# One run for the products of values with turned probabilities of both head groups, and a third place for the turned probabilities

## The chip, the cores and the metric

The kernel runs on one core of one Trainium2 chip. The metric is the device time of one execution in microseconds. Before the change the median of three runs was 742.1 us (741.59 to 742.56). TensorE does matrix products and transposes (PE; its weight loads are PEld), VectorE (DVE), ScalarE (ACT) and GpSimd (POOL) work on elements, SyncE (SP) issues the DMAs.

## What is computed

One layer of a decoder over 512 tokens of 1024 values. Normalized input is projected; two attention mixers run beside each other, and a gated sum of both is added to the input, followed by a squared-ReLU MLP.

```python
proj = rms_norm(x, g_mix) @ w_in
o_a = dsa_mixer(...)   # 8 heads of 64, one shared key and value per token; a token sees its 128 best keys
o_b = nsa_mixer(...)   # 8 heads in 2 groups of 4, a key and a value per group:
                       #   g0 * compressed + g1 * selected + g2 * window
merged = sigmoid(gate_a) * (o_a @ w_up_a) + sigmoid(gate_b) * (o_b @ w_up_b)
x = x + merged @ w_out
x = x + square(relu(rms_norm(x, g_mlp) @ w_ff1)) @ w_ff2

# every branch of both mixers, per token tile and head:
p = softmax(where(valid, q @ k.T * scale - slope * distance, -inf))
o = p @ v
```

## The kernel before

All arithmetic is in float32. Weight products are split into high and low parts, three products each (lines 2143 to 2145). The weights come as panels of up to 512 KB through four slots; ScalarE rounds a panel to its high part (line 1056), GpSimd (line 1020) or VectorE takes the difference as its low part, and the slot is loaded anew when the last product with it is done.

The attention stage, some 98 to 331 us, works in units. A unit is one head of one token tile (128 tokens) of one branch: three branches (selected, window, DSA) times four token tiles times eight heads make 96 units, in that order. Token tile tt (0 to 3) looks back on tt + 1 blocks of 128 keys. One unit goes through four engines: TensorE makes the scores (lines 2312, 2317, 2318), VectorE adds the distance term and takes the row's extreme (lines 1687, 1695), ScalarE takes the exponential and its sum (line 1243), TensorE turns the probabilities block by block (line 2151, psum<-ident,prob), and ScalarE, in the DSA branch VectorE for every other unit, copies them out of PSUM into the tensor probT (lines 1056 and 1715). Four units of one token tile and branch are a group n = u // 4, which shares its values. When a group's four units lie in probT, TensorE multiplies the values with them (lines 2323 to 2346, the product itself in line 2340): tt + 1 key blocks times two products of 64 output columns, each of which shows as two records. The two groups of a token tile share one PSUM bank, and the odd one ends the bank's work; VectorE's step "close" then scales it into the output.

The order on every engine comes from one list, `script` (lines 175 to 320), which each engine reads for its own kinds of steps, so every engine takes its steps strictly in that order. At unit u the list has the scores of u, the turning of u - 3, the exponential of u, then steps tied to units by the tables `early` and `late` (among them the compressed branch: cmpS, cmp_soft, cmp_norm, cmpPT, cmpO; the spread factors inv and fac; the queries of the DSA branch, qaT and qa_low), top-k rounds of the DSA branch on VectorE (lines 1704, 1705), and as many products with weight panels as the hand-written table FILL says. The products of values stand last in a unit: group n can run at unit 4n + 7 or later (lines 295 to 302). For token tiles 0 and 1 the even group waits for its odd partner and both run at the odd one's unit. For token tiles 2 and 3 each group runs at its own unit, four units apart.

probT has two places (line 547); a place holds four key blocks of four heads, so that tiles 0 and 1 fit two groups into one. `wait_probT_free` (line 784) lets a copy into probT wait until the group that held the place has been multiplied. `wait_pv` (line 768) counts even groups by a semaphore of their own and odd ones by the full bank.

PSUM has eight banks: a ring of two for scores, two for turned probabilities, two for weight tiles, and two for outputs. The last ring also serves the transposes of the compressed branch, of the factors and of the queries (lines 368 to 371): the bank is chosen by the unit, and of two steps with one bank the second waits in `open_bank` (line 2132) until the first one's result was taken out.

Of the kernel before, what the change touches and what calls it, by code (L numbers as in the profile page):

```python
# [11 lines left out]
P = 128  # L12
# [11 lines left out]
G = H // KH  # L24
# [3 lines left out]
TT, KT = S // P, D // P  # L28
# [95 lines left out]
def hybrid_layer(nc, xT, x, panels_w, gains_w, small_w, phi1_w, out):  # L124
# [5 lines left out]

    panels = panel_list()
    size = [k * n for _, _, k, _, n in panels]
    assert max(size) == SLOT
    start_of = [P * sum(size[:p]) for p in range(len(panels))]
# [8 lines left out]
    p = 4 * len(PROJ)  # L143

    def gate_tiles(m, p):
        tiles.extend(("gate", m, i, p + i, KT, 0) for i in range(KT))
        return p + KT

    p = gate_tiles(1, p)
# [3 lines left out]
    p = gate_tiles(0, p)  # L153
# [23 lines left out]
    def step(*what):  # L177
        script.append(what)

    atoms = [(t, k) for t, tile in enumerate(tiles) for k in range(tile[4])]  # L180
    UP_A_ATOM = min(i for i, (t, _) in enumerate(atoms) if t == tile_at[("up", 0, 0)])
    next_atom = 0

# [14 lines left out]
    def round_next():  # L198
        step("round", *parts[0])
        half_split.append(parts.pop(0))  # L200
# [36 lines left out]
    def fill(n, until=UP_A_ATOM, now=None):  # L237
        nonlocal next_atom
        for _ in range(min(n, until - next_atom)):
            t, k = atoms[next_atom]  # L240
            next_atom += 1
            while parts and parts[0][0] <= last_panel[t]:
                round_next()
            while half_split and half_split[0][0] <= last_panel[t]:
                step("split", *half_split.pop(0))
            if now is None and k % 2:
                if half_split:
                    step("split", *half_split.pop(0))
                if parts:
                    round_next()  # L250
            step("tile", t, k)
            what, m, i = tiles[t][:3]
            done = k == tiles[t][4] - 1
            if what == "qa" and done:
                at_unit(now + 1, "qa_sum", m, i)
                qa_done[m, i] = now
            if what == "up" and done:
                if now is None:
                    step("mix", t)
                else:  # L260
                    at_unit(now + 1, "mix", t)
            if done and (t + 1 == len(tiles) or tiles[t + 1][3] != tiles[t][3]):
                split_until(last_panel[t] + AHEAD)
# [4 lines left out]
    for u in range(NU + PV_LAG):  # L268
        br, tt = min(u // (TT * H), 2), u // H % TT
        ready = len(half_split)  # L270
        if u < NU:
            step("qk", u)
        if 0 <= u - T_LAG < NU:
            step("pT", u - T_LAG)
        if u < NU:
            step("exp", u)
        if u >= TAKEN_AT and (u - TAKEN_AT) % H == 0:
            step("close", (u - TAKEN_AT) // H)
        for what in early.pop(u, []):
            step(*what)  # L280
        for _ in range(ready):
            step("split", *half_split.pop(0))
        if parts:
            round_next()
        for _ in range(TOPK_ROUNDS[u // H][u % H] if u < NU else 0):
            step("topk", *rounds.pop(0))
        n = FILL[u // H][u % H]
        fill(n - 1, now=u)
        for what in late.pop(u, []):
            unit_of_step[what] = u  # L290
            step(*what)
        if u == SIGMOID_B:
            step("sigmoid", 1)
        fill(min(n, 1), now=u)
        if u >= PV_LAG and (u - PV_LAG) % G == G - 1:
            n = (u - PV_LAG) // G

            if n // 2 % TT > 1:
                step("pv", n)
            elif n % 2:  # L300
                step("pv", n - 1)
                step("pv", n)
    step("close", NU // H - 1)
# [25 lines left out]
    assert SINGLE % SLOTS == 0  # L329
    NSTEPS = PAIRS + len(STEPS)  # L330
    opens = [quad == QUADS[0] for _, quad in STEPS]
    closes = [quad == QUADS[-1] for _, quad in STEPS]
    U_AT = len(QUADS) + 1
# [96 lines left out]
    with ExitStack() as ctx:  # L430
# [7 lines left out]
        def place(name, shape, at, dt=F32):  # L438
            assert name not in names
            names.add(name)  # L440
            return nc.alloc_sbuf_tensor_at(name, shape, dt, offset=base + at)

        K = 1024
# [60 lines left out]
        Z = small + 4 * K  # L504
# [39 lines left out]
        probs = [place(f"prob{i}", [P, S], Z + k * K) for i, k in enumerate((100, 102, 120, 122))]  # L544


        probT = place("probT", [P, 2, TT, G, P], Z + 104 * K)
        fac = place("fac", [P, 4, P], Z + 55 * K)
        square = place("square", [P, TT * H * DH], Z + 100 * K)
        square_late = place("square_late", [P, S], Z + 65 * K)  # L550
# [217 lines left out]
        def wait_pv(eng, n):  # L768
            if n % 2:
                wait_full(eng, ("O", n // 2))  # L770
            else:
                eng.wait_ge(pv_done, n // 2 + 1)

        def probT_of(u):

            _, tt, h = units[u]
            place, j0 = probT_place(u // G)
            return probT[:, place, j0:j0 + tt + 1, h % G % 2 * 2 + h % G // 2, :]

        def probT_place(n):  # L780
            tt = n // 2 % TT
            return (tt, n % 2 * 2) if tt <= 1 else (n % 2, 0)

        def wait_probT_free(eng, u):

            n = u // G
            before = n - (2, 3, 3, 4, 3, 2, 2, 2)[n % 8]
            if before >= 0:
                wait_pv(eng, before)

# [261 lines left out]
        def _(se):  # L1052
# [184 lines left out]
            for kind, *a in script:  # L1237
# [8 lines left out]
                elif kind == "pT" and drains_probT(a[0]) == "scalar":  # L1246
                    u, = a
                    w = (units[u][1] + 1) * P
                    ps = wait_full(se, ("PT", u))
                    wait_probT_free(se, u)  # L1250
                    drained(copy(probT_of(u), ps[:, 0:w].rearrange("p (j t) -> p j t", t=P)), ("PT", u))
                elif kind == "fac":
                    ti, = a
# [219 lines left out]
        def _(ve):  # L1473
# [202 lines left out]
            for kind, *a in script:  # L1676
# [33 lines left out]
                elif kind == "pT" and drains_probT(a[0]) == "vector":  # L1710
                    u, = a
                    w = (units[u][1] + 1) * P
                    ps = wait_full(ve, ("PT", u))
                    wait_probT_free(ve, u)
                    drained(nc.vector.tensor_copy(probT_of(u), ps[:, 0:w].rearrange("p (j t) -> p j t", t=P)),
                            ("PT", u))
                elif kind == "kc_copy":
# [411 lines left out]
        def _(te):  # L2129
# [134 lines left out]
            for j in range(CMP_LEN // 2):  # L2264
                v = j // 8
                n = KH * CP - v
# [31 lines left out]
            for kind, *a in script:  # L2298
                if kind == "qk":
                    s, = a  # L2300
                    br, tt, h = units[s]
# [21 lines left out]
                elif kind == "pv":  # L2323
                    n, = a
                    br, tt, h0 = units[n * G]
# [5 lines left out]
                    for u in range(n * G, (n + 1) * G):  # L2331
                        wait_drained(te, ("PT", u))
                    dst = psum[:, bank[("O", n // 2)][0], half * 2 * P:(half + 1) * 2 * P]
                    place, j0 = probT_place(n)
                    for j in range(tt + 1):
                        v = {SLC: p_kv2[:, j, half * DH:(half + 1) * DH],
                             WIN: p_kv2[:, j, 2 * KVW + half * DH:2 * KVW + (half + 1) * DH],
                             DSA: kv_a[:, j, DH:2 * DH]}[br]
                        for c in range(2):
                            last = mm(dst[c * DH:(c + 1) * DH], v,  # L2340
                                      probT[:, place, j0 + j, 2 * c:2 * c + 2, :].rearrange("p i t -> p (i t)"),
                                      start=j == 0, stop=j == tt)
                    if half:
                        full(last, ("O", n // 2))
# [21 lines left out]
                elif kind == "qaT":  # L2366
                    tt, half = a
                    n = QA_TURN[half, tt]
# [3 lines left out]
                elif kind == "cmpS":  # L2372

                    tt, = a
# [8 lines left out]
                elif kind == "cmpPT":  # L2383
                    tt, = a
# [3 lines left out]
                elif kind == "cmpO":  # L2388
                    tt, = a
# [8 lines left out]
                elif kind == "tile":  # L2398
                    t, k = a
                    what, m, i, p, nk, c0 = tiles[t]  # L2400
# [3 lines left out]
                    if what == "qa":  # L2404
                        n = 2 * P
# [67 lines left out]
            t = [[[part[k][:, i, :] for k in range(KT // 2)] for part in (t_hi, t_lo)] for i in range(4)]  # L2473
# [46 lines left out]
            for m, (half, quad) in enumerate(STEPS):  # L2520
                n = PAIRS + m
# [88 lines left out]
```

How the kernel before makes its waits and increments, by code:

```python
            def link(ins):  # L692
                count[0] += 1
                ins.then_inc(semaphore, 1)
                eng.wait_ge(semaphore, count[0])
# [2 lines left out]
        def wait_full(eng, key):  # L698
            b, n = bank[key]
            eng.wait_ge(bank_full[b], n)
            return psum[:, b, :]
# [1 line left out]
        def wait_drained(eng, key):  # L703
            b, n = bank[key]
            eng.wait_ge(bank_drained[b], n)
# [4 lines left out]
        def wait_released(eng, p):  # L710
            kind, what = released[p]
            if kind == "used":
                eng.wait_ge(panel_used, what)
            elif kind == "product":
                wait_product(eng, *what)
            else:
                wait_full(eng, what)
# [1 line left out]
        def wait_product(eng, n, k):  # L719
            m = n - PAIRS
            if closes[m]:
                wait_full(eng, ("y", STEPS[m][0], k))
            else:
                eng.wait_ge(product_used[k], left_open[m])
# [42 lines left out]
        def wait_pv(eng, n):  # L768
            if n % 2:
                wait_full(eng, ("O", n // 2))
            else:
                eng.wait_ge(pv_done, n // 2 + 1)
# [31 lines left out]
        def wait_split(eng, p):  # L804
            if p in pool_panels:
                eng.wait_ge(pool_split_done, PARTS * (p - pool_panels[0] + 1))
            else:
                others = (len(pool_panels) if p > pool_panels[-1] else 0) + paired_before(p)
                eng.wait_ge(split_done, PARTS * (p + 1 - others))
# [5 lines left out]
        def wait_loaded(eng, p):  # L815
            eng.wait_ge(stage_loaded[p % SLOTS], 16 * (p // SLOTS))
```

## Time and profile before

| | us |
|---|---|
| median of 3 runs | 742.1 (741.59 to 742.56) |
| the profiled execution | 741.73 |
| its span, first to last instruction | 740.0 |
| TensorE busy | 731.7 |
| VectorE busy | 585.3 |
| ScalarE busy | 437.7 |
| GpSimd busy | 177.1 |

A row of the timeline has the start and the duration in us, the engine, the line of the kernel, the operation, what it writes and reads, shapes, and how many records were merged into it; a number in brackets is the engine's idle time before it and what ended it. Matmuls overlap, so a duration is longer than the distance to the next start; what a matmul costs is read from start to start. "issue" as a releaser means that nothing the profile shows was waited for.

### The profile page before, as it was taken

The numbers are of one execution on the slowest core, as the hardware profiler recorded it, in microseconds if no ns is written. First come the engines' busy times: TensorE is split into PE (matmuls) and PEld (weight loads), VectorE is DVE, ScalarE is ACT, GpSimd is POOL, SyncE is SP. The second block draws the span as 40 slices with busy tenths as digits, with TensorE's granted clock in tenths as the row PEclk, the third lists the DMA queues.
The fourth block names the chain that finished last, engine by engine and source line by source line (L and its number), as shares of the span: only waits on it lengthen the run. The fifth ranks groups of instructions, "written<-read, shape, count | busy, mean of one in ns | idle before, by whom it ended". The sixth has DMA issues, their size and how long they took to land.

```text
span 740.0 us, 12690 instructions
## 1 busy us (share of the span) xinstructions
PE 731.7 (99%) x4686; PEld 651.4 (88%) x4686; DVE 585.3 (79%) x1079; ACT 437.7 (59%) x803; POOL 177.1 (24%) x192
## 2 busy tenths in 40 slices
PE   9999999999999999999999999999999999999998
PEld 9998977877997778777888899999999888799997
DVE  5478889769986877666767988988887788897987
ACT  7768377756767897555356555566556544533341
POOL 3110336523555545300012422222220000000000
PEclk9999999999999999999999999999999999999999
DMA  9621221111111111102533333333332332323332
GB/s 336 252 81 50 76 87 58 57 29 58 53 54 47 49 58 58 57 31 85 199 115 96 105 114 105 96 97 104 114 115 86 100 100 86 108 92 114 115 123 77
DMA packets 22861, 71.00 MB, mean 96 GB/s; under 512 B 2448, under 2 KB 5648, under 8 KB 22544
## 3 DMA queue, kind: packets, MB, share of 16 engines
q1 hardware_dynamic: 22800, 70.19, 30.5%
q8 instruction: 38, 0.62, 0.3%
q14 instruction: 23, 0.19, 0.1%
HBM read 68.08 MB, written 2.10 MB: 95 GB/s over the span
## 4 chain that ended last, share of the span: by engine, by line
PE 83%; DVE 8%; ACT 5%; issue 2%; DMA 1%; POOL 0%; DVEq 0%; SPq 0%; POOLq 0%
PE psum L2143 23%; PE psum L2145 22%; PE psum L2144 22%; PE psum L2151 5%; PE psum L2340 4%; PE psum L2317 2%; PE psum L2318 2%; DVE w_lo L1481 1%; DMA x2T<-in_xT 1%; ACT w_hi L1056 1%; DVE prob L1695 1%; ACT h L1056 1%; ACT q_st L1056 1%; DVE x2T L1848 1%; PE psum L2158 1%
## 5 line engine op out<-in xcount | busy, mean ns | idle before, releaser
L1056 ACT ACTIVATE w_hi<-stage 128x512 fp32r<-128x512 f32 (+4 forms) x149 | 114.7, 777 | 30.6 <-PE psum L2145 26.8
L2143 PE MATMUL psum<-hT_hi,w_hi 128*128 128x256 f32 (+1 forms) x324 | 113.5, 350 | 0.8 <-DVE q_st L1637 0.6
L2144 PE MATMUL psum<-hT_lo,w_hi 128*128 128x256 f32 (+1 forms) x324 | 107.3, 331 | 0.0
L2145 PE MATMUL psum<-hT_hi,w_lo 128*128 128x512 f32 (+1 forms) x264 | 90.6, 343 | 0.0
L1481 DVE TENSOR_TENSOR w_lo<-stage,w_hi 128x1024 fp32r<-128x1024 f32 (+4 forms) x58 | 56.8, 985 | 41.3 <-ACT w_hi L1056 37.1
L1056 ACT ACTIVATE w_hi<-s_sum 128x1024 fp32r<-128x1024 f32 x46 | 48.7, 1060 | 54.3 <-PE psum L2145 52.0
L2144 PE MATMUL psum<-a_lo,w_hi 128*128 128x512 f32 (+1 forms) x224 | 77.0, 344 | 0.0
L1243 ACT ACTIVATE prob<-prob,neg_max 128x128 f32<-128x128 f32 (+3 forms) x96 | 53.8, 560 | 35.4 <-DVE neg_max L1695 34.7
L1020 POOL TENSOR_TENSOR w_lo<-stage,w_hi 128x512 fp32r<-128x512 f32 x46 | 59.6, 1300 | 36.2 <-ACT w_hi L1056 36.0
L2143 PE MATMUL psum<-t_hi,w_hi 128*128 128x256 f32 x240 | 67.9, 283 | 0.0
L2144 PE MATMUL psum<-t_lo,w_hi 128*128 128x256 f32 x240 | 67.9, 283 | 0.0
L2143 PEld LDWEIGHTS psum<-hT_hi,w_hi 128*128 128x128 f32 x324 | 61.7, 190 | 4.6 <-DVE q_st L1637 0.8
L2144 PEld LDWEIGHTS psum<-hT_lo,w_hi 128*128 128x128 f32 x324 | 61.9, 191 | 3.2
L2143 PE MATMUL psum<-w_hi,hT_hi 128*128 128x256 f32 (+4 forms) x184 | 63.3, 344 | 0.4 <-ACT p_q L1056 0.4
L2145 PE MATMUL psum<-w_hi,hT_lo 128*128 128x256 f32 (+4 forms) x184 | 61.0, 331 | 0.0
L2144 PE MATMUL psum<-w_lo,hT_hi 128*128 128x256 f32 (+4 forms) x184 | 60.9, 331 | 0.0
L1890 DVE TENSOR_TENSOR s_lo<-s_sum,w_hi 128x1024 fp32r<-128x1024 f32 x46 | 54.9, 1221 | 4.0 <-ACT w_hi L1056 3.7
L2145 PEld LDWEIGHTS psum<-hT_hi,w_lo 128*128 128x128 f32 x264 | 50.0, 190 | 6.1
L2145 PE MATMUL psum<-t_hi,s_lo 128*128 128x256 f32 x180 | 50.9, 283 | 0.0
L2143 PE MATMUL psum<-a_hi,w_hi 128*128 128x512 f32 x128 | 49.9, 390 | 0.3 <-DVE a_lo L1863 0.3
L2145 PE MATMUL psum<-a_hi,w_lo 128*128 128x512 f32 x128 | 49.8, 389 | 0.0
L1056 ACT ACTIVATE probT<-psum 128x128 f32<-128x128 f32 (+3 forms) x80 | 34.3, 429 | 21.9 <-PE psum L2151 21.7
(316 smaller groups left out, 2042.4 us busy)
## 6 DMA issues: line engine op xcount, KB each, us to landing
stage<-in_panels SPq DMA_DIRECT2D x104, 512.0 KB, 3.6
xT_in<-in_xT SPq DMA_DIRECT2D x8, 260.0 KB, 5.1
x_in<-in_x SPq DMA_DIRECT2D x4, 512.0 KB, 7.3
phi<-in_phi SPq DMA_DIRECT2D x2, 1024.0 KB, 6.8
x2T<-in_xT SPq DMA_DIRECT2D x1, 2048.0 KB, 9.0
stage<-in_panels SPq DMA_DIRECT2D x8, 212.0 KB, 5.1
stage<-in_panels SPq DMA_DIRECT2D x4, 408.0 KB, 3.1
stage<-in_panels SPq DMA_DIRECT2D x4, 384.0 KB, 5.0
```

The costliest lines, as they stand in the source:

```text
L1020: nc.gpsimd.tensor_tensor(w_lo[:, p % SLOTS, cols], stage[:, p % SLOTS, cols], w_hi[:, p % SLOTS, cols].bitcast(F32), ALU.subtract)\
L1056: return nc.scalar.activation(dst, src, ACT.Copy, scale=scale)
L1243: nc.scalar.activation(prob[:, 0:w], prob[:, 0:w], ACT.Exp, scale=-1.0, bias=neg_max[:, s % PROBS:s % PROBS + 1], accum_out=row_sum[:, s:s ...
L1481: tt_op(w_lo[:, p % SLOTS, cols], stage[:, p % SLOTS, cols], hi_place(p)[:, cols].bitcast(F32), ALU.subtract)\
L1890: tt_op(s_lo[sums_of(n)][:, two, :].rearrange("p a n -> p (a n)"), s_sum[sums_of(n)][:, two, :].rearrange("p a n -> p (a n)"), w_hi[:, 3 - ...
L2143: mm(dst, a_h, b_h, start=start, stop=False)
L2144: mm(dst, a_h, b_l, start=False, stop=False)
L2145: return mm(dst, a_l, b_h, start=False, stop=stop)
L2151: last = nc.tensor.transpose(dst[0:cols, i * rows:(i + 1) * rows], src, ident[0:rows, 0:rows])
L2317: mm(dst, q, k_hi, start=True, stop=False)
L2318: full(mm(dst, q, k_lo, start=False, stop=True), ("S", s))
L2340: last = mm(dst[c * DH:(c + 1) * DH], v, probT[:, place, j0 + j, 2 * c:2 * c + 2, :].rearrange("p i t -> p (i t)"), start=j == 0, stop=j = ...
```

## The change

The even group of token tiles 2 and 3 no longer runs at its own unit: for every token tile both groups' products run one behind the other at the odd group's unit. As the turned probabilities of an even group of tiles 2 and 3 are now kept for four units longer, probT becomes three tensors of one place each (8 KB per partition; two of them where the old tensor lay, the third behind them), with a table that gives each of the eight groups of a branch its place, and another that says which group's products must have run before a copy into the place. The products, their number and their operands are the same.

```diff
--- before.py
+++ after.py
@@ -295,9 +295,7 @@
         if u >= PV_LAG and (u - PV_LAG) % G == G - 1:
             n = (u - PV_LAG) // G
 
-            if n // 2 % TT > 1:
-                step("pv", n)
-            elif n % 2:
+            if n % 2:
                 step("pv", n - 1)
                 step("pv", n)
     step("close", NU // H - 1)
@@ -544,7 +542,7 @@
         probs = [place(f"prob{i}", [P, S], Z + k * K) for i, k in enumerate((100, 102, 120, 122))]
 
 
-        probT = place("probT", [P, 2, TT, G, P], Z + 104 * K)
+        probT = [place(f"probT{i}", [P, TT, G, P], Z + k * K) for i, k in enumerate((104, 112, 126))]
         fac = place("fac", [P, 4, P], Z + 55 * K)
         square = place("square", [P, TT * H * DH], Z + 100 * K)
         square_late = place("square_late", [P, S], Z + 65 * K)
@@ -775,16 +773,15 @@
 
             _, tt, h = units[u]
             place, j0 = probT_place(u // G)
-            return probT[:, place, j0:j0 + tt + 1, h % G % 2 * 2 + h % G // 2, :]
+            return probT[place][:, j0:j0 + tt + 1, h % G % 2 * 2 + h % G // 2, :]
 
         def probT_place(n):
-            tt = n // 2 % TT
-            return (tt, n % 2 * 2) if tt <= 1 else (n % 2, 0)
+            return ((0, 0), (0, 2), (1, 0), (1, 2), (2, 0), (0, 0), (1, 0), (2, 0))[n % 8]
 
         def wait_probT_free(eng, u):
 
             n = u // G
-            before = n - (2, 3, 3, 4, 3, 2, 2, 2)[n % 8]
+            before = n - (3, 4, 4, 5, 5, 4, 3, 3)[n % 8]
             if before >= 0:
                 wait_pv(eng, before)
 
@@ -2338,7 +2335,7 @@
                              DSA: kv_a[:, j, DH:2 * DH]}[br]
                         for c in range(2):
                             last = mm(dst[c * DH:(c + 1) * DH], v,
-                                      probT[:, place, j0 + j, 2 * c:2 * c + 2, :].rearrange("p i t -> p (i t)"),
+                                      probT[place][:, j0 + j, 2 * c:2 * c + 2, :].rearrange("p i t -> p (i t)"),
                                       start=j == 0, stop=j == tt)
                     if half:
                         full(last, ("O", n // 2))
```

## Rows read from the trace of the kernel before

**Rows 1.** The page: the span, part 1 for TensorE, part 2 for its granted clock.

```profile
span 740.0 us, 12690 instructions
...
PE 731.7 (99%) x4686; PEld 651.4 (88%) x4686; DVE 585.3 (79%) x1079; ACT 437.7 (59%) x803; POOL 177.1 (24%) x192
...
PEclk9999999999999999999999999999999999999999
```

**Rows 2.** Waits, 120 to 335 us: who <- released by: total us, times, longest.

```profile
...
PEld psum L2340 <- issue: 4.4, 18, 0.4
...
```

**Rows 3.** TensorE's timeline: start us, duration us, engine, line, operation, names, shapes, count.

```profile
139.79 1.95 PE L2340 MATMUL psum<-probT,p_kv 128*64 128x256 f32 x16
...
149.66 1.51 PE L2340 MATMUL psum<-probT,p_kv 128*64 128x256 f32 x12
151.11 0.50 PE L2317 MATMUL psum<-ks,q_st 128*128 128x512 f32 x1
151.44 0.39 PE L2318 MATMUL psum<-ks,q_st 128*128 128x512 f32 x1
...
171.46 0.39 PE L2144 MATMUL psum<-hT_lo,w_hi 128*128 128x512 f32 x1
171.69 0.40 PE L2145 MATMUL psum<-hT_hi,w_lo 128*128 128x512 f32 x1
172.02 1.95 PE L2340 MATMUL psum<-probT,p_kv 128*64 128x256 f32 x16
173.90 0.39 PE L2312 MATMUL psum<-kw,q_st 128*128 128x256 f32 x1
```

**Rows 4.** Timeline of all engines, 166 to 185 us; in brackets idling before it.

```profile
166.50 0.69 DVE L1695 CUSTOM_DVE_ANT_0 prob<-psum,dist 128x512 f32<-128x512 f32 x1 [1.19 <-issue]
...
174.34 1.29 POOL L1020 TENSOR_TENSOR w_lo<-stage,w_hi 128x512 fp32r<-128x512 f32 x1 [0.43 <-ACT w_hi L1056]
174.43 1.49 DVE L1776 TENSOR_TENSOR cmp_e<-cmp_e,cmp_sum 128x256 f32<-128x256 f32 x1
...
175.97 0.44 PE L2151 MATMUL psum<-ident,cmp_e 128*128 128x128 f32 x2
...
180.84 0.63 PE L2151 MATMUL psum<-ident,fac 128*128 128x128 f32 x4 [0.31 <-POOL fac L1014]
...
184.22 0.39 PE L2312 MATMUL psum<-kw,q_st 128*128 128x256 f32 x1
```

**Rows 5.** Window: length, busy of PE, PEld, DVE, ACT, POOL; clock; DMA share.

```profile
...
166.50:180.80 14.30, 14.03 (x89) 11.08 (x87) 13.68 (x37) 8.97 (x24) 4.90 (x4) 1.00 0.13 38
...
```

**Rows 6.** Timeline of all engines, 150 to 153 us.

```profile
150.61 0.43 DVE L1776 TENSOR_TENSOR cmp_e<-cmp_e,cmp_sum 128x256 f32<-128x256 f32 x1
...
152.70 0.38 PE L2151 MATMUL psum<-ident,cmp_e 128*128 128x128 f32 x2
```

**Rows 7.** Timeline of all engines, 231 to 235 us.

```profile
231.33 0.95 ACT L1056 ACTIVATE q_st<-psum,gains 64x256 fp32r<-64x256 f32 x2
...
233.33 1.00 DVE L1637 SCALAR_TENSOR_TENSOR q_st<-psum,gains,q_st 64x256 fp32r<-64x256 f32 x2
...
234.81 0.38 PE L2151 MATMUL psum<-ident,qa_n 128*128 128x128 f32 x2
```

**Rows 8.** Timeline of all engines, 252.5 to 255.5 us.

```profile
252.83 1.00 DVE L1637 SCALAR_TENSOR_TENSOR q_st<-psum,gains,q_st 64x256 fp32r<-64x256 f32 x2
...
255.27 0.38 PE L2151 MATMUL psum<-ident,qa_n 128*128 128x128 f32 x2
```

**Rows 9.** Timeline of all engines, 307.5 to 309 and 325 to 327.5 us.

```profile
307.58 0.68 DVE L1819 TENSOR_TENSOR g<-g,psum 128x512 f32<-128x512 f32 x1
...
308.72 0.48 PE L2143 MATMUL psum<-oT_hi,w_hi 128*128 128x512 f32 x1
...
325.15 0.96 POOL L1012 COPY fac<-row_inv 128x512 f32<-128x512 f32 x1 [10.09 <-DVE row_inv L1787]
...
327.13 0.60 PE L2151 MATMUL psum<-ident,fac 128*128 128x128 f32 x4
```

## The prediction

> **What bounds the kernel now.** I read the page first: TensorE is busy 99% of the 740.0 us at the full granted clock [rows 1], so time comes off only where a TensorE instruction is removed or one of its pauses goes. I then read the waits of the attention stage (120 to 335 us). The products with the turned probabilities, line 2340, are preceded by 18 pauses of 4.4 us in all, one per run, released by nothing but "issue" [rows 2]: a run costs something by itself. The third reading was TensorE's timeline around such runs, for their price. The last one, and the one that decides, was the timeline of all engines in the stretches between the old place and the new place of the moved products. There the reader is to see whether TensorE waits for nobody (then work may be taken from in front of it) or already goes in step with VectorE. From 166.5 to 180.8 us it is in step: VectorE is busy 13.68 of 14.30 us [rows 5], TensorE takes up the compressed branch's transposes at 175.97, just as VectorE's last operation for them ends (174.43 + 1.49 = 175.92), and the spread factors at 180.84 only after 0.31 us of idling for GpSimd [rows 4].
>
> **What a run costs.** Twelve records take 1.45 us to the next start (149.66 to 151.11), sixteen 1.88 (172.02 to 173.90), so four take 0.43, and 1.88 is 4 x 0.43 + 0.16 of tail. The start before a run is 0.33 us ahead of it (171.69 to 172.02) where products follow each other at 0.23 (171.46 to 171.69): 0.10 more. The first product behind one holds 0.33 (151.11 to 151.44) in place of 0.23: 0.10 again. So a run costs about 0.35 us beside its products. Two groups in one run have no second price: a first token pair's run of both groups (139.79) and a single group of the last tile (172.02) have sixteen records each and the same 1.95 us [rows 3]. The Trainium skill, "TensorEngine Tiling (Array Packing)", section Key Properties, says that changing the tiling mode drains the engine; these products fill 64 of the 128 columns, their neighbours all 128, and by the rule alone the change takes out twelve such switches and nothing speaks against it. That is the second case below.
>
> **The change part by part.** No instruction is added or removed. Six even groups (token tiles 2 and 3 of three branches) go from unit 4n+7 to unit 4n+11, in front of their odd partner: six runs fewer, 6 x 0.35 = 2.1 us. The moved step issues products alone, no DMA, and passes no queue but TensorE's own. The weight products between the two places end earlier and release their panel's next load earlier; the DMA engines are 13% busy there [rows 5], so that meets nothing. On TensorE's queue the four units in between start 1.65 us (1.45 + 0.20) or about 2.05 us (1.88 + 0.20) earlier. Behind the partner the moved products cost 3 x 0.43 = 1.29 or 4 x 0.43 = 1.72 us. So a stretch gains 0.35 us if TensorE finds everything ready, and loses up to its 1.29 or 1.72 us if it is pinned to another engine. The six stretches, each against its own release:
>
> First (150 to 163). The compressed branch's transposes, 152.70, would come at 151.05; VectorE's last operation for them ends at 150.61 + 0.43 = 151.04 [rows 6], and nothing of VectorE's there waits for the moved products. In [rows 4] such a start is 0.05 behind the end, with a weight load then uncovered. I take 0.1 us, and another 0.1 for the products of the same branch, which then stand close behind ScalarE's copy. Net -0.15 (bounds -0.35 and 0).
>
> Second (172 to 184). VectorE's row from 166.50 has no idling after it that TensorE ends: its 13.68 us are fixed by the scores handed over at 166.5, before the moved place. So the transposes stay at 175.97 and the factors at 180.84, both less the 0.15 of the first stretch; the 2 us taken out in front become waiting. Behind, the run at 182.34 is 1.72 us longer and the next scores (184.22) are as much later. Net +1.72 (bounds: +0.66, if the VectorE chain lost its 1.06 us, below; +2.0). What is queued behind the waiting transposes is a weight product, the next scores and turned probabilities; VectorE has its own work until then, and waits about 1 us for the scores behind the double run, which it has spare further on.
>
> Third (230 to 242). The second query transposes (234.81, then 233.16) write the PSUM bank that the first ones use until VectorE's two low-part operations end. Those can begin only behind ScalarE's high parts, 231.33 + 0.95 = 232.28, take 1.00, and end at 233.30 [rows 7]: 0.25 us of waiting. Net -0.10 (bounds -0.35 and +0.3).
>
> Fourth (252 to 265). The same pair: 255.27 would come at 253.2, VectorE's low parts end at 252.83 + 1.00 = 253.83 [rows 8], and VectorE is fixed there by work of earlier units: 0.73 us with the 0.1 of a bare start. The factors of this tile, further on, are then not waited for. Net +0.38 (bounds -0.35 and +1.0).
>
> Fifth (304 to 313). The product at 308.72 waits for a bank that VectorE empties at 307.58 + 0.68 = 308.26; it would come at 307.07. VectorE's chain in front of it is released by the same, now earlier scores, and ends by my reading 1.25 us sooner, near 307.0 [rows 9]. Net -0.35 (bounds -0.35 and +0.5).
>
> Sixth (321 to 328). The factors at 327.13 would come at 325.1, GpSimd's copy for them (325.15 + 0.96 = 326.11) moves up by about as much as the copy of the turned probabilities in front of it, 1.25 us or more [rows 9]. Net -0.35 (bounds -0.35 and +0.6).
>
> Sum: -0.15 + 1.72 - 0.10 + 0.38 - 0.35 - 0.35 = +1.15 us. All behind the stage is released by TensorE's own products and moves with it. The third place costs nothing: a copy of turned probabilities waits for a group whose products now run at least four units before it, as before, so what stands behind it on ScalarE or VectorE meets no new wait; where that failed it would show as a ScalarE wait on line 2340. Profiled span 740.0 + 1.15 = 741.15; outside of the span stand 1.73 us (741.73 - 740.0), so 742.9; the median of the runs is 0.37 above the profiled one, so 743.2.
>
> **The rivals.** Case B, only the runs count: every stretch gains 0.35, 740.0. For it: 99% busy, and the tail of every run is real [rows 1 to 3]. Against it: 175.97 and 180.84 [rows 4]. It needs VectorE's chain to start earlier, which no row allows.
>
> Case C, the pinned chain gets shorter. VectorE's operation at 174.43 took 1.49 us, the same one at 150.61 took 0.43 [rows 4, 6]; beside the long one GpSimd's panel operation had begun at 174.34. The Trainium skill, "GPSIMD Engine Reference", section Key points, says that GpSimd shares its SBUF interfaces with VectorE and contends with VectorE operations that have two SBUF inputs; the trace agrees (1.49 against 0.43). They begin 0.09 us apart, so a small shift could part them; then the second stretch costs 1.72 - 1.06 = 0.66 and the sum is +0.1: 742.2. Against it: both operations hang on the same VectorE step by way of ScalarE, so they move together.
>
> Case D, slower: the same collision falls upon another operation that now releases TensorE, the low parts at 252.83 first, with a panel operation of GpSimd not 2 us away. It decides when GpSimd begins before the low parts end, and costs up to 1.06 us more: +2.2, 744.3. For it: TensorE is now pinned in four stretches in place of one. Against it: the low parts read PSUM for one input. What the clock does behind a wait of 2 us no row shows; it is granted in full in all forty slices [rows 1], and a fall to half speed would add to this case.
>
> That the change does not do what it says (a copy waits for a place) I hold for nearly excluded; it would be slower, some 744.
>
> **How the numbers follow.** Forecast 0.50, own range 742.3 to 744.0; B 0.08; C 0.20; D 0.20; the last 0.02. About 0.2% (1.5 us) is what a measurement here can tell from no change. The forecast's own spread puts a good quarter above 743.6 (0.15), nearly all the rest within; C is within, but for a little that goes to faster with B; D and the last are nearly all slower: slower 0.37, within 0.53, faster 0.10. The range goes from 741.4 (C with the first and fifth stretches at their best) to 744.6 (D with the bounds of the third and sixth), and leaves out B and the worst of D.
>
> **What would show it.** Right: 12 runs of line 2340, their "issue" pauses near 12/18 of 4.4 us; TensorE waiting about 2 us for line 1776 in the second stretch and under 1 us for line 1637 in the fourth; scores behind the double run about 1.6 us later than 184.22. Wrong: the transposes of the second stretch starting well before 175.8; a VectorE operation there much shorter than 1.49; a wait on TensorE behind 185 us that was not there; the later stages not shifted by what the attention stage ends with.

## The result

The changed kernel takes 744.4 us (median of 6 runs, 743.76 to 744.84), the kernel before 741.54 us (6 runs, 741.13 to 742.56, three of them those of the table above): a ratio of 1.0034, 95% interval 1.0023 to 1.0045. It is slower by 2.9 us. The forecast was 743.2 us, with most of the chance (0.53) on a change within 0.2%. The time lies in the stated range (741.4 to 744.6), but outside the forecast's own range (742.3 to 744.0); to "slower" the prediction had given 0.37. The profiled execution took 743.93 us. Line numbers of the changed kernel are 3 below those of before.

First the page of the changed kernel, as [rows 1]:

```profile
span 742.2 us, 12686 instructions
...
PE 731.7 (99%) x4686; PEld 653.2 (88%) x4686; DVE 585.0 (79%) x1079; ACT 437.4 (59%) x803; POOL 178.8 (24%) x192
...
PEclk9999999999999999999999999999999999999999
```

TensorE's busy time is the same to the tenth (731.7), although there are six runs less: the span grew by 2.2 us, and the page alone does not say where. The waits from 120 to 335 us (who <- released by: total us, times, longest), for [rows 2]:

```profile
PEld psum L2337 <- issue: 2.6, 12, 0.4
```

Twelve runs with 2.6 us of pauses in place of eighteen with 4.4: the change does what it says. What it cost stands in the timeline of the second stretch (start us, duration us, engine, line, operation, names, shapes, count, idling before it), which answers to [rows 4]:

```profile
172.42 1.30 POOL L1017 TENSOR_TENSOR w_lo<-stage,w_hi 128x512 fp32r<-128x512 f32 x1 [2.64 <-ACT w_hi L1053]
...
173.13 0.61 DVE L1771 TENSOR_TENSOR cmp_sum<-cmp_sum,gate_b 128x8 f32<-128x8 f32 x1
...
173.41 0.40 PE L2142 MATMUL psum<-hT_hi,w_lo 128*128 128x512 f32 x1
...
174.12 1.26 POOL L1017 TENSOR_TENSOR w_lo<-stage,w_hi 128x512 fp32r<-128x512 f32 x1 [0.41 <-ACT w_hi L1053]
174.24 1.43 DVE L1773 TENSOR_TENSOR cmp_e<-cmp_e,cmp_sum 128x256 f32<-128x256 f32 x1
...
175.72 0.44 PE L2148 MATMUL psum<-ident,cmp_e 128*128 128x128 f32 x2 [1.92 <-DVE cmp_e L1773]
...
178.01 1.92 PE L2391 MATMUL psum<-cmp_pT,vc_diag 128*128 128x128 f32 x8
...
186.82 0.39 PE L2309 MATMUL psum<-kw,q_st 128*128 128x256 f32 x1
```

The transposes of cmp_e start at 175.72 (175.97 before), held by the same VectorE operation, and TensorE idles 1.92 us ahead of them. That was forecast. What was not: the eight compressed products at 178.01 take 1.92 us, and the next scores come 2.60 us late (184.22 before), not 1.6. The windows of that stretch (length; busy of PE, PEld, DVE, ACT, POOL; granted clock; DMA share; GB/s) say why:

```profile
173.00:175.70 2.70, 0.80 (x4) 0.32 (x2) 2.60 (x5) 1.53 (x4) 1.98 (x2) 1.00 0.01 3
175.70:180.00 4.30, 4.28 (x21) 4.04 (x22) 3.45 (x13) 1.85 (x6) 0.56 (x1) 0.60 0.00 0
180.00:183.00 3.00, 3.00 (x25) 2.87 (x24) 2.78 (x8) 2.06 (x5) 1.42 (x2) 1.00 0.30 59
```

Behind the wait the granted clock has a mean of 0.60 for 4.3 us: most of that stretch at 1.2 GHz in place of 2.4. A slice of the page (18.6 us) hides it. TensorE counts as busy there (4.28 of 4.30 us), which is how its busy time stayed at 731.7 with six runs less; a kernel further on that joins all six and keeps the clock (the chain a step earlier) has 730.6.

The other two waits that were forecast, in the timeline of TensorE in the third and of all engines in the fourth stretch, for [rows 7, 8]:

```profile
235.53 0.40 PE L2142 MATMUL psum<-hT_hi,w_lo 128*128 128x512 f32 x1
236.11 0.41 PE L2148 MATMUL psum<-ident,qa_n 128*128 128x128 f32 x2 [0.19 <-DVE q_st L1634]
...
254.88 1.29 POOL L1024 TENSOR_TENSOR g<-g,rstd_bc 128x512 f32<-128x512 f32 x1 [6.22 <-ACT g L1053]
...
255.49 0.99 DVE L1634 SCALAR_TENSOR_TENSOR q_st<-psum,gains,q_st 64x256 fp32r<-64x256 f32 x2
...
255.62 0.40 PE L2142 MATMUL psum<-hT_hi,w_lo 128*128 128x512 f32 x1
...
256.63 0.41 PE L2148 MATMUL psum<-ident,qa_n 128*128 128x128 f32 x2 [0.61 <-DVE q_st L1634]
```

The shift of the scores behind each stretch (changed kernel less before, by their starts) gives the net of each beside its forecast:

| stretch | starts compared, us | shift | net | forecast |
|---|---|---|---|---|
| ahead of all | 141.67, 141.60 | -0.07 | | |
| first | 163.14, 162.94 | -0.20 | -0.13 | -0.15 |
| second | 184.22, 186.82 | +2.60 | **+2.80** | +1.72 |
| third | 242.25, 244.90 | +2.65 | +0.05 | -0.10 |
| fourth | 264.78, 267.90 | +3.12 | +0.47 | +0.38 |
| fifth | 314.53, 317.29 | +2.76 | -0.36 | -0.35 |
| sixth (first product behind the run) | 330.23, 332.68 | +2.45 | -0.31 | -0.35 |
| end of span | 740.0, 742.2 | +2.2 | | |

Five of six nets are within 0.15 us of the forecast. The second alone is off, by 1.1 us.

### The profile page after: what moved, and what is told of

Its sections match the earlier page's. It is cut to its first block, busy times and chain, and to the rows that moved or that the text cites. A ratio compares the mean times of both kernels' runs of the same rounds, so it can differ in the third digit from the quotient of the medians.

```text
span 742.2 us, 12686 instructions
## 1 busy us (share of the span) xinstructions
PE 731.7 (99%) x4686; PEld 653.2 (88%) x4686; DVE 585.0 (79%) x1079; ACT 437.4 (59%) x803; POOL 178.8 (24%) x192
## 4 chain that ended last, share of the span: by engine, by line
PE 83%; DVE 9%; ACT 5%; issue 2%; DMA 1%; POOL 0%; DVEq 0%; SPq 0%; POOLq 0%
PE psum L2140 22%; PE psum L2142 22%; PE psum L2141 22%; PE psum L2148 5%; PE psum L2337 4%; PE psum L2314 2%; PE psum L2315 2%; DVE w_lo L1478 1%; DMA x2T<-in_xT 1%; ACT w_hi L1053 1%; DVE q_st L1634 1%; ACT q_st L1053 1%; DVE prob L1692 1%; PE psum L2391 1%; DVE x2T L1845 1%
```

## The experiments

Theory 1: the loss is the second stretch, 1.7 us because TensorE is pinned there to the making of cmp_e, and 1.1 us because the clock falls behind the wait. Each kernel ran beside the kernel before on the same chip (741.6 to 742.2 us there); the ratios are to that time.

**One group alone, and all but that one.** The group is the even one of token tile 3 in the first branch (selected; the first text below calls it the window branch's), n = 6, which runs at unit 31 in the kernel before. The diff is that of the first kernel; the second has (6, 99) in place of the list, of which only 6 occurs.

```diff
-            if n % 2:
-                step("pv", n - 1)
+            if n in (4, 12, 14, 20, 22):
+                step("pv", n)
+            elif n % 2:
+                if n - 1 not in (4, 12, 14, 20, 22):
+                    step("pv", n - 1)
                 step("pv", n)
```

> The kernel before, except that one even group alone (the window branch's first, token tile 3 of the first branch's run at unit 31, the second stretch) goes to its partner's run; the third place is kept. Theory 1 (the loss sits in the second stretch: TensorE is pinned to VectorE's chain, 1.7 us, and the clock falls behind the 2 us wait, 1.1 us more): about 2.8 us over before, 744.3 us, with the 2 us wait of TensorE for VectorE's cmp_e and a stretch at about half clock behind it. Rival (all merged groups, or the third place itself, cost alike, about 0.5 us each): 742.0 us.

> The changed kernel, except that this one even group keeps its own run at unit 31; the other five are merged. Theory 1: the second stretch is as before, the rest comes to about -0.3 us: 741.2 us, no fall of the clock at 176 us. Rival (all groups cost alike): 743.9 us.

Measured: that group alone 744.35 us (ratio 1.0029, 1.0018 to 1.0039), the other five 741.13 us (0.9991, 0.9982 to 1.0). One group of six carries the whole loss; "all alike" and "the third place costs" fall, since both kernels have the third place. The profiled execution of the first gave more than was asked. TensorE's timeline in it:

```profile
173.12 0.40 PE L2145 MATMUL psum<-hT_hi,w_lo 128*128 128x512 f32 x1
175.42 0.44 PE L2151 MATMUL psum<-ident,cmp_e 128*128 128x128 f32 x2 [1.91 <-DVE cmp_e L1776]
...
176.95 1.06 PE L2394 MATMUL psum<-cmp_pT,vc_diag 128*128 128x128 f32 x8
```

The windows of the wait and of the stretch behind it, in the same execution:

```profile
173.00:175.60 2.60, 0.69 (x5) 0.26 (x4) 2.50 (x4) 1.23 (x4) 1.68 (x2) 1.00 0.01 3
175.60:180.00 4.40, 4.37 (x32) 3.90 (x31) 4.19 (x16) 2.38 (x8) 0.86 (x1) 1.00 0.00 0
```

The same wait (1.91 us), but the clock stayed at 1.00, and the products take 1.06 us. The shift goes from -0.51 (162.63) ahead of the stretch to +1.17 (185.39) behind it: +1.68, the forecast's 1.72. So this one execution is the forecast without the clock. It took 742.96 us at a mean clock of 1.000; the other six runs of that kernel lie at 0.998 and between 743.99 and 745.05.

**Keep the clock.** Eight products that nobody reads, into the bank the transposes overwrite.

```diff
+                    if tt == 1:
+                        spare = open_bank(("cmpPT", tt))
+                        for _ in range(8):
+                            mm(spare, hT_hi[:, 0, 0:P], hT_hi[:, 0, :], start=True, stop=True)
                     te.wait_ge(cmp_p, tt + 1)
```

> The changed kernel with eight extra products of 512 columns, whose result nobody reads, in the PSUM bank of the compressed branch's transposes ahead of TensorE's 2 us wait in the second stretch (1.8 us of TensorE's time that was waiting). It adds work and removes nothing. Theory 1: the transposes still start near 175.7 us, the clock stays full behind them, the stretch's net falls from +2.8 to +1.7: 743.3 us. Rival (the extra time in the stretch is not the clock's, but for example PSUM or weight loads that are slow behind the wait): 744.4 us or more.

Measured: 743.01 us (1.0014, 1.0005 to 1.0023), 1.4 us under the changed kernel for 1.8 us of added work. TensorE's timeline, the added products first:

```profile
173.53 1.97 PE L2385 MATMUL psum<-hT_hi 128*128 128x512 f32 x8
175.65 0.44 PE L2148 MATMUL psum<-ident,cmp_e 128*128 128x128 f32 x2
...
177.18 1.06 PE L2395 MATMUL psum<-cmp_pT,vc_diag 128*128 128x128 f32 x8
```

The transposes start no later, and what follows runs at full clock. The stretch's net is +1.71 (scores at 162.83 and 185.62: -0.31 to +1.40). Both halves of theory 1 now stand apart: by the rows, 1.7 for the pinning and 1.1 for the clock. By the medians the clock's part is somewhat more, 1.4 us here (744.4 to 743.0); where the rest lies, no row shows.

**Fill the wait with work that has to be done anyway.** Three weight products from unit 37 into unit 32.

```diff
-               [3, 0, 3, 0, 0, 4, 2, 4], ...
+               [6, 0, 3, 0, 0, 1, 2, 4], ...
```

> The changed kernel with three weight products (three matmuls each, 2.1 us) moved from unit 37 to unit 32, ahead of the transposes that wait: same work, another order. Theory 1: the wait for VectorE's cmp_e all but goes (under 0.3 us), the clock stays, and what the double run delays is regained at unit 37: 741.3 us, about 3 us under the changed kernel. Rival (TensorE is not pinned by VectorE's chain; VectorE's work waits for TensorE and moves with it): the transposes come 2 us later than 175.7 and the time stays near 744.4 us. A second rival: the wait is only handed on to the factors or the next scores: 743 to 744 us.

Measured: 741.93 us (0.9998, 0.9990 to 1.0007): 2.5 us back, 0.6 less than hoped. TensorE's timeline, at the pinned transposes and one token tile on:

```profile
175.80 0.44 PE L2148 MATMUL psum<-ident,cmp_e 128*128 128x128 f32 x2
...
177.71 0.46 PE L2391 MATMUL psum<-cmp_pT,vc_diag 128*128 128x128 f32 x2 [0.20 <-ACT cmp_pT L1053]
...
195.84 0.91 PE L2391 MATMUL psum<-cmp_pT,vc_diag 128*128 128x128 f32 x6 [0.56 <-ACT cmp_pT L1053]
```

The transposes did not move (175.80) though TensorE had 2 us more to do ahead of them: they are pinned, and the first rival falls. The second rival holds in part: TensorE now idles 0.20 and 0.56 us for ScalarE's copy cmp_pT, here and at the next token tile, where it had the three weight products of unit 37 in between before.

**Shorten VectorE's work in the pinned stretch.** Three top-k rounds out of it.

```diff
-               [2, 0, 2, 1, 0, 0, 1, 0], [2, 0, 2, 1, 0, 0, 0, 0], ...
+               [2, 0, 2, 2, 1, 0, 0, 0], [0, 0, 2, 2, 0, 0, 0, 0], ...
```

> The changed kernel with three of VectorE's top-k rounds (1.25 us each) moved out of the second stretch: the one of unit 30 to unit 27, the two of unit 32 to units 28 and 35, where VectorE idled 2.04, 1.18 and 1.77 us. Theory 1 (TensorE is pinned there by VectorE's chain): the transposes start 1.25 us sooner against the stretch's first scores, the wait falls from 2.1 to about 0.85 us, the clock stays: 742.1 us; 741.1 us if GpSimd's panel operation no longer lies on VectorE's last one (1.43 us now). Rival (the chain is set by ScalarE's exponentials or by TensorE itself, not by VectorE's work): 744.4 us, unchanged.

Measured: 743.8 us (1.0017, 1.0008 to 1.0026). Here my theory lost and the rival was right. The timeline of all engines in the pinned stretch:

```profile
170.59 0.68 DVE L1692 CUSTOM_DVE_ANT_0 prob<-psum,dist 128x512 f32<-128x512 f32 x1
...
171.20 0.68 DVE L1692 CUSTOM_DVE_ANT_0 prob<-psum,dist 128x512 f32<-128x512 f32 x1
...
172.04 0.40 ACT L1260 ACTIVATE cmp_e<-cmp_e 128x256 f32<-128x256 f32 x1
...
172.47 0.42 DVE L1769 TENSOR_REDUCE cmp_sum<-cmp_e 128x8 f32<-128x256 f32 x1 [0.58 <-ACT cmp_e L1260]
...
173.04 1.30 POOL L1017 TENSOR_TENSOR w_lo<-stage,w_hi 128x512 fp32r<-128x512 f32 x1 [2.65 <-ACT w_hi L1053]
173.16 1.19 DVE L1771 TENSOR_TENSOR cmp_sum<-cmp_sum,gate_b 128x8 f32<-128x8 f32 x1
...
174.74 1.26 POOL L1017 TENSOR_TENSOR w_lo<-stage,w_hi 128x512 fp32r<-128x512 f32 x1 [0.41 <-ACT w_hi L1053]
174.85 1.43 DVE L1773 TENSOR_TENSOR cmp_e<-cmp_e,cmp_sum 128x256 f32<-128x256 f32 x1
...
176.34 0.44 PE L2148 MATMUL psum<-ident,cmp_e 128*128 128x128 f32 x2 [1.91 <-DVE cmp_e L1773]
```

With the round of unit 30 gone, VectorE begins the second scores' row 1.2 us sooner and then idles 0.58 us for ScalarE's exponential of cmp_e, which stands in ScalarE's queue behind the exponential of unit 30. That shadow takes about half of the round's 1.25 us. The rest goes beside GpSimd: VectorE's multiplication by the gates begins that much sooner, lasts 1.19 us in place of 0.61, and ends as GpSimd's panel operation does (174.35 and 174.34; in the changed kernel 173.74 and 173.72). That GpSimd holds it up is read from these ends; no run here takes that operation away alone. TensorE's wait is 1.91 us as before, and the stretch's net +2.80 (scores at 163.55 and 187.43). The eleven runs fall in two groups: five at a mean clock of 1.000 with a mean of 742.65 us, six at 0.998 with 744.22. So what this kernel gained at the median (0.6 us; 1.3 if each is taken against the kernel before on its chip) goes in part with the clock of some runs, and the rows show no other gain in this stretch. No run here shows whether the move has to do with the clock staying up more often.

**Move the two query transposes that wait.** From here on some kernels carry the top-k rounds' move too.

```diff
-QA_PLACES = 52, 53, 55, 56, 60, 62, 64, 68
+QA_PLACES = 52, 53, 55, 59, 60, 62, 67, 68
```

> The same, and the two query transposes that wait for a PSUM bank in the third and fourth stretch are put elsewhere (half 1 of token tile 0 from unit 56 to 59, of tile 2 from unit 64 to 67, ahead of a double run that covers the bank's draining). Theory: both waits go (0.35 and 0.78 us): 1.1 us under the run with the top-k move alone, 741.0 us (740.0 us if the GpSimd operation has parted). Rival (the wait is handed on to the next user of the bank, the factors or the next query transposes): no change against it, 742.1 us.

> The kernel before with the same top-k rounds and query transposes moved: the control. Theory: TensorE waited for little there, so only the 0.3 to 0.5 us at the factors of the second stretch can go: 741.5 us; the changed kernel with the same moves is then 0.5 to 1.5 us below it, which is what joining six runs is worth once nothing pins TensorE (bound: 6 x 0.35 = 2.1 us). Rival (the moves help by themselves, joining does nothing): as fast as the changed kernel with the moves, or faster.

> The changed kernel with the even group of the second stretch kept in its own run (as in the run with all but that group, 741.13 us) and the two query transposes moved. Theory: 741.1 less 0.35 and 0.78: 740.0 us. Rival (the bank wait is handed on): 741.1 us.

Measured: 747.39 (1.0071, 1.0057 to 1.0085), 749.38 (1.0098, 1.0085 to 1.0112) and 744.78 us (1.0034, 1.0021 to 1.0047): the two with runs joined are 3.6 us worse than without the move (743.8 and 741.13 us), where 1.1 us of gain was expected, and the control is 7.9 us above its forecast of 741.5. TensorE's timeline of the first of them:

```profile
242.56 0.41 PE L2148 MATMUL psum<-ident,qa_n 128*128 128x128 f32 x2 [1.07 <-ACT fac L1053]
...
249.71 0.41 PE L2148 MATMUL psum<-ident,qa_n 128*128 128x128 f32 x2 [1.52 <-DVE q_st L1634]
```

Factors and query transposes share that PSUM bank. In its new place the first transpose waits for the factors' copy, and the next one for the low parts of the first. The rival "handed on" was right, and dearer than written. The control, with separate runs, is 2.0 us above the joined one (forecast: 0.5 to 1.5), but it has a wait of 2.53 us of its own at 274.67, so this pair does not price the joining.

**The chain itself a step earlier.** The exponential of cmp_e ahead of unit 30's, and the normalisation with it, on top of the top-k move.

```diff
         for i, kind in enumerate(("cmp_soft", "cmp_exp", "cmp_norm")):
-            at_unit(s0 + 1 + i, kind, tt, at=early)
+            if tt == 1 and i:
+                at_unit(s0 + i, kind, tt, at=early if i == 2 else late)
+            else:
+                at_unit(s0 + 1 + i, kind, tt, at=early)
```

> The run with the top-k rounds moved away, and in the second stretch ScalarE's exponential of the compressed branch a step earlier (unit 29, ahead of the exponential of unit 30) and VectorE's normalisation with it (unit 30 in place of 31). Refined theory 1 (the chain that pins TensorE runs VectorE, ScalarE, VectorE: in the run with the top-k move VectorE idles 0.58 us for ScalarE's cmp_e and the transposes don't come sooner): the normalisation begins near 170.7 in place of 172.4, the wait of 2.1 us falls under 0.4 us, the clock stays full: 741.5 us (741.0 to 742.2), about 2.9 us under the changed kernel. Rival (the pinning is elsewhere, for example the wait for cmp_e is only the last of several releases): 743.5 us or more.

Measured: 741.05 us, before 741.75 (0.9990, 0.9981 to 0.9999), 3.35 us under the changed kernel's 744.4. The timeline of all engines:

```profile
170.47 0.42 ACT L1263 ACTIVATE cmp_e<-cmp_e 128x256 f32<-128x256 f32 x1 [1.67 <-DVE cmp_e L1766]
...
170.97 0.41 DVE L1772 TENSOR_REDUCE cmp_sum<-cmp_e 128x8 f32<-128x256 f32 x1
...
171.65 0.17 DVE L1774 TENSOR_TENSOR cmp_sum<-cmp_sum,gate_b 128x8 f32<-128x8 f32 x1
...
172.31 0.42 DVE L1776 TENSOR_TENSOR cmp_e<-cmp_e,cmp_sum 128x256 f32<-128x256 f32 x1
...
172.68 1.31 POOL L1020 TENSOR_TENSOR w_lo<-stage,w_hi 128x512 fp32r<-128x512 f32 x1 [2.52 <-ACT w_hi L1056]
...
174.03 0.38 PE L2151 MATMUL psum<-ident,cmp_e 128*128 128x128 f32 x2
...
175.99 1.13 PE L2394 MATMUL psum<-cmp_pT,vc_diag 128*128 128x128 f32 x8 [0.33 <-ACT cmp_pT L1056]
```

The last operation for cmp_e ends at 172.73, 1.3 us ahead of its transposes, and TensorE waits for nobody there; behind them 0.33 us of waiting for ScalarE's copy cmp_pT is left, about what the factors cost in the kernel before (0.31). The last operation also takes 0.42 us in place of 1.43: it is all but over when GpSimd's panel operation starts at 172.68. Against the stretch's first scores it ends 3.3 us sooner than in the changed kernel: 1.85 us come from the new order, and 1.45 us from the shorter times of this operation and of the multiplication by the gates (0.17 us in place of 0.61), neither of which lies beside a panel operation for long any more. The stretch's net is -0.39 (scores at 163.32 and 184.01: +0.18 to -0.21): the 0.35 us of a run, as in the free stretches. Theory 1 holds with ScalarE in the chain, and with GpSimd's panel operations beside it.

**The fourth stretch's wait, and everything together.** First the kernel with all but that one group joined, one top-k round from unit 62 to 67:

```diff
-               ... [1, 0, 0, 1, 1, 0, 2, 0], [1, 0, 2, 1, 1, 0, 0, 0],
+               ... [1, 0, 0, 1, 1, 0, 1, 0], [1, 0, 2, 2, 1, 0, 0, 0],
```

> The run with all but the second stretch's group joined (741.13 us), and one top-k round of VectorE moved from unit 62, where it stands ahead of the low parts that release the fourth stretch's query transposes, to unit 67. Theory: the fourth stretch's 0.78 us wait goes, no other user of the bank is touched: 740.4 us. Rival (the low parts are set by ScalarE's high parts or by the scores, not by the round): 741.1 us.

Measured: 741.10 us (0.9991, 0.9982 to 1.0), against 741.13 without the move: nothing. VectorE's and TensorE's timeline:

```profile
252.00 0.69 DVE L1695 CUSTOM_DVE_ANT_0 prob<-psum,dist 128x512 f32<-128x512 f32 x1 [1.26 <-issue]
...
252.73 1.00 DVE L1637 SCALAR_TENSOR_TENSOR q_st<-psum,gains,q_st 64x256 fp32r<-64x256 f32 x2
...
253.88 0.41 PE L2151 MATMUL psum<-ident,qa_n 128*128 128x128 f32 x2 [0.32 <-DVE q_st L1637]
```

The wait is 0.32 us, from 0.6. VectorE now idles 1.26 us ahead of the row of unit 63, whose scores TensorE starts only at 251.25, and the low parts stand behind that row: the rival was right for the rest. Then the chain kernel with this round moved, the low parts put ahead of that row, and two weight products taken from unit 34 into unit 33 (the first text below says one), one of them ahead of the compressed products; and the kernel before with the same moves:

```diff
-        at_unit(u + 1, "qa_low", tt, half, at=early)
+        if (tt, half) == (1, 1):
+            at_unit(u, "qa_low", tt, half)
+        else:
+            at_unit(u + 1, "qa_low", tt, half, at=early)
...
-               [3, 0, 3, 0, 0, 4, 2, 4], ...
+               [3, 2, 1, 0, 0, 4, 2, 4], ...
```

> The run with the compressed branch's chain a step earlier (741.05 us), with its two largest new waits taken away as well: one top-k round from unit 62 to 67 and the low parts of the fourth stretch's query transposes behind their own unit instead of behind the next scores' row (0.77 us waited there), and one weight product from unit 34 into unit 33, ahead of the compressed products (0.49 us waited there). Theory: both waits go, 1.26 us: 739.8 us. Rival (a wait is handed on to the next release, as with the moved query transposes): 741.0 us or more.

> The kernel before with all these moves: the control. Theory: TensorE waited for next to nothing there, only the 0.47 us at the factors can go: 741.3 us, 1.5 us above its partner with the runs joined; of the 6 x 0.35 = 2.1 us that joining saves, that partner still loses some to the waits of the third stretch. Rival (the moves are what helps, not the joined runs): no more than 0.3 us above its partner.

Measured: 741.87 us (1.0002, 0.9993 to 1.0011) and 742.72 us (1.0013, 1.0004 to 1.0022). The two waits went, and two others came, in the timeline of the first:

```profile
179.81 0.63 PE L2154 MATMUL psum<-ident,fac 128*128 128x128 f32 x4 [0.97 <-DVE o_b L1783]
...
259.01 0.63 PE L2154 MATMUL psum<-ident,fac 128*128 128x128 f32 x4 [0.77 <-DVE q_st L1640]
```

Both times the next user of the bank waits for the one before it. The first text's rival held. Both kernels have the same moves and both wait 0.97 us for o_b, so their difference prices the joining where the wait for cmp_e is gone: 0.85 us, of a bound of 2.1. That lies between the second text's theory (1.5) and its rival (0.3); the wait of 0.77 us is in the joined kernel alone.

## Why the prediction was right, and where it was not

- **Price of a run** (0.35 us): right. The free stretches gained 0.31 to 0.39, and the pauses fell from 18 to 12.
- **First, third to sixth stretch**: right within 0.15 us, the two waits for a bank included (measured start to start, 0.35 for 0.25 and 0.78 for 0.73).
- **Second stretch, "+1.72 (bounds: +0.66 ...; +2.0)"**: this is the step that failed, in size. The pinning is as forecast (1.68 and 1.71 in the two experiments that kept the clock). The measured +2.80 is outside its bounds because the stretch behind the wait was costed at the full clock. The prediction said that no row shows what the clock does behind a wait of 2 us, and named a fall under case D; but the sum has no term for it, and neither has the upper bound of this stretch. Measured, that term is 1.1 us: a mean of 0.60 over 4.3 us, in which the same eight products take 1.92 us in place of 1.06.
- **The range held in part by luck.** It was built on 742.1 us for the kernel before, which then measured 741.54. As differences, 1.1 us was forecast and the range's upper end is 2.5; measured are 2.9 by the medians and 2.5 by the ratio. From 742.1 the changed kernel would have come out at 744.6 to 745.0, on the range's end or beyond it. The ends don't follow from the cases named for them either: the bounds of the third and sixth stretch alone lead from 743.2 to 744.6, without case D's 1.06, and case C with the first stretch at its best (the fifth is at its best already) is 742.0, not 741.4.
- **"VectorE's row ... its 13.68 us are fixed"**: the end was right, the reason half wrong. A busy VectorE looked like a bound, but of a top-k round in it about half stood in ScalarE's shadow and the rest went beside a panel operation of GpSimd; the chain is VectorE, ScalarE, VectorE, with its last steps stretched beside GpSimd. The forecast did not hang on it, the repair did.
- **Case B (only the runs count, 740.0)** fell on the pinned stretch. **Case C** fell: the panel operation and VectorE's last one still start together (0.12 us apart, 0.09 before) and the latter still takes 1.43 us; they parted only where the chain was moved without its panel operation. **Case D** gave the right time (744.3), but not by its mechanism: the low parts take 0.99 us in the fourth stretch (1.00 before) although GpSimd's operation at 254.88 overlaps them, and the extra microsecond is the clock. A copy waiting for a place did not occur.
- **The chances**: 0.53 for a change within 0.2% was too much, since a term known to be unpriced could only add.

What stays open is 0.25 us that the stages behind attention took less in this execution than in that of before. Offsets of this size need no cause in the edits: the scores of unit 20 start between 141.16 and 142.29 us in kernels that are alike up to there.

## What to carry to other kernels

A move that frees one engine in front of a release it does not control only buys waiting: find the release first, then ask what runs behind the wait and at what clock. An engine that is busy all through a stretch is not yet the bound; take one operation out of it and see whether its successor comes sooner or idles. Where several steps share a PSUM bank, a move can hand the wait to the next user (in five of the runs here it did), while moving the chain that makes the data ended the wait for cmp_e.

## What the runs showed of the hardware that was not expected

TensorE's granted clock fell behind an idle stretch of only 1.92 us, to a mean of 0.60 over the next 4.3 us, and cost 1.1 us in the profiled execution (2.80 less 1.7). It does not always fall: behind the same wait of 1.91 us it stayed at 1.00 in one execution of the single-group kernel, and behind a longer one in the control of the query transposes, by its windows:

```profile
271.90:274.60 2.70, 0.24 (x2) 0.00 (x0) 1.01 (x3) 2.49 (x8) 1.34 (x2) 1.00 0.00 0
274.60:278.60 4.00, 3.93 (x20) 3.38 (x21) 3.75 (x12) 2.43 (x7) 1.98 (x2) 1.00 0.00 0
```

One and the same kernel (the one with the top-k rounds moved) has runs of both kinds, 1.57 us apart in their means. The Trainium skill, "TensorE: Matmul & The Clock Gate", section Part 1: The HAM clock gate, says that the stretches of time over which the chip judges this engine's activity run on freely and do not start with the kernel. Runs of both kinds would fit that; no run here shows the judging itself, and why the clock fell in one execution and not in another stays open.

VectorE's last operation for cmp_e took 0.42 us alone and 1.43 us beside a GpSimd operation that had begun 0.12 us earlier; and the multiplication of cmp_sum by the gates, 128x8 elements, varied between 0.17 us (chain a step earlier, no panel operation beside it) and 0.61 or 1.19 us (changed kernel; top-k rounds moved), each time up to the end of a panel operation of GpSimd.
